# Key projection of a hybrid encoder layer on scaled tokens, with the shift added afterwards

**Profiler page.** The page is one execution under the profiler, slowest core; times in us unless marked ns, Lnnn a source line. Parts: engine busy times, 40 slices in busy tenths (PEclk is TensorE's granted clock), DMA queues, the critical chain, the costliest instruction groups (busy, mean ns, idle before and its releaser), DMA issues.

```text
span 464.0 us, 8700 instructions; the slowest of 8 cores (454.8 to 464.0 us)
## 1 busy us (share of the span) xinstructions
PE 441.6 (95%) x3286; PEld 395.5 (85%) x3286; DVE 311.2 (67%) x763; ACT 160.0 (34%) x404; POOL 43.3 (9%) x153
## 2 busy tenths in 40 slices
PE   7889999999999999799999999999999999999991
PEld 6657776996997887698888889989799999999991
DVE  2324345598877873787888478986787777777614
ACT  1524465731586541424343341101432222230003
POOL 0000010000010010000011010000322222230000
PEclk9879999999999999899999999999999999999997
DMA  7998999763798259487479859998378998888911
GB/s 174 287 314 251 282 343 328 253 248 136 238 298 305 97 204 289 191 273 287 181 233 348 279 168 335 304 311 295 114 274 260 342 307 287 277 280 287 292 61 47
DMA packets 25189, 116.91 MB, mean 252 GB/s; under 512 B 3174, under 2 KB 6808, under 8 KB 15548
## 3 DMA queue, kind: packets, MB, share of 16 engines
q1 hardware_dynamic: 19620, 97.88, 64.9%
q0 software_dynamic: 4656, 16.87, 10.5%
q10 hardware_dynamic: 872, 1.62, 1.0%
HBM read 114.16 MB, written 2.20 MB: 251 GB/s over the span
## 4 chain that ended last, share of the span: by engine, by line
PE 81%; DMA 7%; DVE 6%; DVEq 3%; ACT 1%; issue 1%; SPq 1%; ACTq 0%
PE ps L485 50%; DMA ada_panel<-in_w_ada 5%; PE ps L535 3%; DMA w_ring<-in_w_v 3%; PE ps L536 3%; PE ps L540 2%; DVEq L1167 2%; PE ps L649 2%; PE ps L650 2%; PE ps L651 2%; PE ps L566 2%; PE ps L499 1%; PE ps L672 1%; PE ps L701 1%; DVE ada_prod L1218 1%
## 5 line engine op out<-in xcount | busy, mean ns | idle before, releaser
L485 PE MATMUL ps<-x_then_h,w_ring 128*128 128x136 f32 (+2 forms) x736 | 99.7, 292 | 0.0
L485 PEld LDWEIGHTS ps<-x_then_h,w_ring 128*128 128x128 f32 x736 | 92.0, 189 | 7.1 <-issue 4.0
L485 PE MATMUL ps<-h,w_ring 128*128 128x136 f32 x672 | 78.1, 279 | 0.3 <-ACT u_rows L1137 0.3
L485 PEld LDWEIGHTS ps<-h,w_ring 128*128 128x128 f32 x672 | 77.9, 190 | 0.5 <-ACT u_rows L1137 0.5
L1218 DVE CUSTOM_DVE_ANT_0 ada_prod<-ada_ring,silu_bc 128x1024 f32<-128x1024 f32 x48 | 58.6, 1221 | 6.0 <-DMA ada_ring<-in_w_adaT 4.2
L485 PE MATMUL ps<-ffn_act,w_ring 128*128 128x134 f32 x352 | 40.5, 277 | 0.0
L485 PEld LDWEIGHTS ps<-ffn_act,w_ring 128*128 128x128 f32 x352 | 40.4, 189 | 0.0
L414 POOL DMA_DIRECT2D ada_ring<-in_w_adaT x24 | 12.9, 538 | 260.8 <-DVEq L1222 199.1
L1137 ACT ACTIVATE u_rows<-ps,ffn_consts 128x136 f32<-128x136 f32 x44 | 16.3, 374 | 59.1 <-PE ps L485 57.2
L1112 ACT ACTIVATE squares<-residual 128x136 f32<-128x136 f32 (+1 forms) x16 | 5.0, 316 | 64.4 <-DVEq L1554 64.4
L535 PE MATMUL ps<-w_key_hi,h_hi 128*128 128x512 f32 x56 | 25.0, 446 | 0.0
(11 more groups left out here) (348 smaller groups left out, 766.2 us busy)
## 6 DMA issues: line engine op xcount, KB each, us to landing
w_ring<-in_w_own SPq DMA_DIRECT2D x68, 1024.0 KB, 6.0
ada_ring<-in_w_adaT POOLq DMA_DIRECT2D x24, 512.0 KB, 7.4
ada_panel<-in_w_ada SPq DMA_DIRECT2D x7, 1024.0 KB, 7.4
x_then_h<-in_x SPq DMA_DIRECT2D x8, 528.0 KB, 9.9
w_ring<-in_w_v SPq DMA_DIRECT2D x8, 512.0 KB, 8.2
w_ring<-in_x_tok SPq DMA_DIRECT2D x8, 448.0 KB, 6.1
w_key<-in_w_k SPq DMA_DIRECT2D x3, 512.0 KB, 8.9
ada_gate_k<-in_w_adaT POOLq DMA_DIRECT2D x3, 512.0 KB, 10.5
```

Source lines behind the costliest of these rows:

```text
L485: last = mm(out, ring[:, s % NS, col:col + P], x, start=(k == 0), stop=(k == kts - 1))
```

**Old kernel.**

| what | before |
|---|---|
| median of 3 runs | 462.7 us |
| profiled execution, its own time | 465.93 us |
| its span, slowest core (all cores) | 464.0 us (454.8 to 464.0) |
| TensorE matmul busy | 441.6 us, 95% |
| VectorE / ScalarE / GpSimd busy | 311.2 / 160.0 / 43.3 us |
| chain that ended last | PE 81%, DMA 7%, DVE 6%, DVEq 3% |
| bytes by DMA, mean rate | 116.91 MB, 252 GB/s |
| GB/s in the first eight of 40 slices | 174, 287, 314, 251, 282, 343, 328, 253 |

**Reference program.**

```python
mod = jax.nn.silu(c) @ prm['w_ada'] + prm['b_ada']
sh1, sc1, g1, sh2, sc2, g2 = jnp.split(mod[:, None, :], 6, axis=-1)
h = x * (1 + sc1) + sh1
z = h @ prm['w_in']          # q_A k_A v_A q_B k_B v_B i_B f_B o_B gate_A gate_B
qa, ka, va, qm, km, vm, ig, fg, og, ga, gb = jnp.split(z, Z_OFFSETS, axis=-1)
...                          # attention, mLSTM (state over all earlier tokens), merge
x = layer_norm(ALPHA * x + g1 * (merged @ prm['w_out']), prm['ln1_w'], prm['ln1_b'])
h = x * (1 + sc2) + sh2
f, conv_new = conv_ffn(h, conv_buf, prm['w_up'], prm['b_up'], prm['conv_w'], prm['conv_b'], prm['w_down'])
x = layer_norm(ALPHA * x + g2 * f, prm['ln2_w'], prm['ln2_b'])
```

**Patch.** The first panels hold the scale half of w_ada alone, so the key stage works on x*(1+scale) without the shift. The shift is computed as VectorE dots: its rows of w_ada come as tiles of 512 KB, asked for behind each token tile, into four buffers, two of which are the unused halves of the panel buffers. SiLU(c) on all partitions, which the dots read, is made in the launch from an identity matrix (VectorE builds two diagonals, TensorE multiplies them by ones), in place of a transfer of 1 MB and a sigmoid on it. ScalarE adds the shift to the tokens that later products read; the keys of earlier tokens get shift @ w_k added once (eight products and one more on TensorE, seven additions on VectorE), and the gates get shift @ w_g as a bias. A few smaller things change with it: which semaphores count the late tiles, the order of the constants, and the number of warm-up products.

```diff
@@ -286,7 +286,8 @@
         ub = after("u_rows", [P, 4, 2 * MO])
         cv = after("conv_rows", [P, 4, CW])
         assert place["end"] <= o_kt_end
-        sg_tmp = at("sigmoid_c", [P, 2, D], o_kt)
+        dg = at("silu_diag", [P, 2, D], o_kt)
+        shk = after("shift_k", [P, 2, D])
         assert place["end"] <= o_kt_end
 
         ps = ctx.enter_context(nc.psum_tensor("ps", [P, 8, 512], F32))
@@ -294,19 +295,18 @@
...
-        g2_in = [sem(f"gate2_in{i}") for i in range(KT)]
+        sh_in = [sem(f"shift_in{i}") for i in range(4)]
+        g2_in = [sem(f"gate2_in_{name}") for name in ("key", "x", "rows")]
         x_in = [sem(f"x_in{i}") for i in range(KT)]
-        wk_in = [sem(f"wk_in{i}") for i in range(KT)]
+        wk_in = {i: sem(f"wk_in{i}") for i in (0, 1, 2, 4, 6)}
...
@@ -346,6 +346,12 @@
                 return g2x[:, n - 3, :]
             return g2r[0][:, n - 5, :] if n < 7 else g2r[1][:, :]
 
+        def shift_tile(i):
+            return shk[:, i % 2, :] if i % 4 < 2 else pan[:, i % 2, D:2 * D]
+
+        def late_group(n):
+            return (0, 3) if n < 3 else (1, 2) if n < 5 else (2, 3)
+
         KO_BANKS = (7, 6, 5, 4)
         PIECES = ((0, MO, 0), (MO, NO, 1))
         SAMPLE_BANKS = ((3, 7), (0, 5), (1, 6), (2, 4))
@@ -353,21 +359,23 @@
         @block.sync
         def _(sp):
             sp.dma_start(c2[:, :, :], io["c_cols"]).then_inc(S["c2_in"], 16)
-            for s in range(2):
-                sp.dma_start(pan[:, 0, s * D:s * D + D], io["w_ada1"][0][:, s * D:s * D + D]).then_inc(pan0_in[s], 16)
+            sp.dma_start(ident[:, :], io["ident"]).then_inc(S["mask_in"], 16)
             for k in range(KT):
                 wait(sp, S["pan_used"], k - 1)
-                if k == 1:
-                    sp.wait_ge(pan0_in[1], 16)
-                if k:
-                    sp.dma_start(pan[:, k % 2, :], io["w_ada1"][k]).then_inc(pan_in[k % 2], 16)
+                sp.dma_start(pan[:, k % 2, 0:D], io["w_ada1"][k]).then_inc(pan_in[k % 2], 16)
                 if k < 2:
                     sp.dma_start(wk[:, k, :], io["w_k"][:, k, :]).then_inc(wk_in[k], 16)
                 elif k % 2 == 0:
                     sp.dma_start(wk[:, k:k + 2, :], io["w_k"][:, k:k + 2, :]).then_inc(wk_in[k], 16)
-                sp.dma_start(xh[:, k, :], io["x"][:, k, :]).then_inc(x_in[k], 16)
-            for s in range(2):
-                sp.dma_start(sbc[:, s, :], io["c_bc"][:, s, :]).then_inc(c_in[s], 16)
+                if k == 0:
+                    sp.dma_start(xh[:, 0, 0:J0 * P], io["x"][:, 0, 0:J0 * P]).then_inc(x_in[0], 16)
+                    sp.dma_start(xh[:, 0, J0 * P:], io["x"][:, 0, J0 * P:]).then_inc(S["late_in"], 16)
+                else:
+                    sp.dma_start(xh[:, k, :], io["x"][:, k, :]).then_inc(x_in[k], 16)
+                    wait(sp, S["shd_used"], k - 4)
+                    sp.dma_start(shift_tile(k - 1), io["w_adaT"][k - 1]).then_inc(sh_in[(k - 1) % 4], 16)
+            sp.wait_ge(S["shd_used"], KT - 4)
+            sp.dma_start(shift_tile(KT - 1), io["w_adaT"][KT - 1]).then_inc(sh_in[3], 16)
...
                 wait(pool, S["ada_used"], ada_freed(q))
+                if q in (1, 3):
+                    pool.wait_ge(S["shd_used"], (KT - 1, KT)[q // 2])
                 pool.dma_start(ada[:, ADA_SLOT[q], :], io["w_adaT"][i * KT + m]).then_inc(ada_in2[ADA_SLOT[q]], 16)
...
             def ada_panel(k):
 
-                if k:
-                    pe.wait_ge(pan_in[k % 2], 16 * ((k + 1) // 2))
+                pe.wait_ge(pan_in[k % 2], 16 * (k // 2 + 1))
                 for c in range(KT):
-                    if k == 0 and c % 4 == 0:
-                        pe.wait_ge(pan0_in[c // 4], 16)
                     r = slice(32 * (c % 4), 32 * (c % 4) + 32)
-                    last = mm(ps[r, 0, 0:2 * P], scp[:, c, :], pan[:, k % 2, 2 * P * c:2 * P * (c + 1)], start=(c < 4), stop=(c >= 4),
+                    last = mm(ps[r, 0, 0:P], scp[:, c, :], pan[:, k % 2, P * c:P * (c + 1)], start=(c < 4), stop=(c >= 4),
                               skip_group_check=True)
                 last.then_inc(S["pan_used"], 1)
 
             def ada_turn(k):
 
                 pe.wait_ge(S["asm_rdy"], k + 1)
+                mm(ps[:, 0, P:P + 2], asm[:, k % 2, 0:P], sel2[:, :], start=True, stop=True, skip_group_check=True).then_inc(S["at_rdy"], 1)
+
+            def silu_rows(s):
+
+                pe.wait_ge(S["dg_rdy"], s + 1)
                 for i in range(2):
-                    last = mm(ps[:, 0, 2 * P + 2 * i:2 * P + 2 * i + 2], asm[:, k % 2, i * P:(i + 1) * P], sel2[:, :], start=True, stop=True,
-                              skip_group_check=True)
-                last.then_inc(S["at_rdy"], 1)
+                    mm(ps[:, 4 + 2 * s + i, :], one1[:, :], dg[:, s, i * 512:i * 512 + 512], start=True, stop=True).then_inc(S["sb_rdy"], 1)
 
             pe.wait_ge(S["one_rdy"], 1)
             def constant(n):
 
                 for _ in range(n):
-                    mm(ps[:, 7, 0:P], one1[:, :], one1[:, :], start=True, stop=True)
-
-            constant(20)
+                    mm(ps[:, 1, 0:P], one1[:, :], one1[:, :], start=True, stop=True)
+
+            constant(9)
+            silu_rows(0)
+            silu_rows(1)
             pe.wait_ge(S["scp_rdy"], 1)
             ada_panel(0)
-            constant(3)
             pe.wait_ge(S["sel_in"], 16)
             ada_turn(0)
             constant(5)
...
                     if k == 0 and j == J0:
                         pe.wait_ge(S["h0_rdy"], 1)
+                        pe.wait_ge(S["sb_cp"], 4)
...
@@ -549,6 +561,19 @@
             for n in range(3):
 
                 wait(pe, S["kt_free"], n)
+                if n == 2:
+                    pe.wait_ge(S["shm_rdy"], KT)
+                    for k in range(KT):
+                        r = slice(32 * (k % 4), 32 * (k % 4) + 32)
+                        last = mm(ps[r, 0, NW:NW + 1], wg[:, k, :], mod[:, 0, k, 0:1], start=(k < 4), stop=(k >= 4), skip_group_check=True)
+                    last.then_inc(S["gshift_rdy"], 1)
+                    pe.wait_ge(S["shb_rdy"], 1)
+                    pe.wait_ge(S["kt_free"], 3)
+                    for k in range(KT):
+                        r = slice(32 * (k % 4), 32 * (k % 4) + 32)
+                        last = mm(ps[r, 3, :], scp[:, k, :], wk[:, k, :], start=(k < 4), stop=(k >= 4), skip_group_check=True)
+                    last.then_inc(S["ck_part"], 1)
+                    pe.wait_ge(S["hb_rdy"], KT)
                 for k in range(KT):
                     r = slice(32 * (k % 4), 32 * (k % 4) + 32)
                     last = mm(ps[r, n, 0:NW], wg[:, k, :], xh[:, k, n * NW:(n + 1) * NW], start=(k < 4), stop=(k >= 4), skip_group_check=True)
@@ -562,6 +587,8 @@
                         pe.wait_ge(S["gate_cp"], n + 1)
                         last = mm(ps[0:36, n, 0:NW], selg[:, :], gp[:, n * NW:(n + 1) * NW], start=True, stop=True)
                     last.then_inc(S["gate_rdy"], 1)
+                    pe.wait_ge(S["ck_cp"], 1)
+                    mm(ps[:, 3, :], asm[:, 0, 0:P], ktok[:, JT, :], start=True, stop=True).then_inc(S["ck_rdy"], 1)
...
             pe.wait_ge(S["kt_free"], JT)
+            pe.wait_ge(S["kc_rdy"], 1)
...
+            for i in range(2):
+                a.wait_ge(S["sb_rdy"], i + 1)
+                A(sbc[:, i // 2, i % 2 * 512:i % 2 * 512 + 512], ps[:, 4 + i, :], ACT.Copy).then_inc(S["sb_cp"], 1)
+
+            def shift_in(i):
+
+                a.wait_ge(S["shm_rdy"], i + 1)
+                a.wait_ge(S["hl_rdy"], i + 1)
+                a.wait_ge(S["hs_rdy"], i + 1)
+                A(xh[:, i, X_KV:TP], xh[:, i, X_KV:TP], ACT.Identity, bias=mod[:, 0, i, 0:1])
+                A(xh[:, i, TP:NX], xh[:, i, TP:NX], ACT.Identity, bias=mod[:, 0, i, 1:2]).then_inc(S["hb_rdy"], 1)
 
             for k in range(KT):
                 a.wait_ge(wk_in[k if k < 2 else k // 2 * 2], 16)
@@ -864,30 +903,43 @@
                 a.wait_ge(x_in[k], 16)
                 a.wait_ge(S["mod_rdy"], k + 1)
                 if k == 0:
-                    A(h_hi[:, 0, 0:J0 * P], xh[:, 0, 0:J0 * P], ACT.Identity, scale=mod[:, 1, 0, 0:1], bias=mod[:, 0, 0, 0:1]).then_inc(S["hh_rdy"], 1)
-                    A(h_hi[:, 0, J0 * P:], xh[:, 0, J0 * P:JT * P], ACT.Identity, scale=mod[:, 1, 0, 0:1], bias=mod[:, 0, 0, 0:1]).then_inc(S["h0_rdy"], 1)
+                    A(h_hi[:, 0, 0:J0 * P], xh[:, 0, 0:J0 * P], ACT.Identity, scale=mod[:, 1, 0, 0:1]).then_inc(S["hh_rdy"], 1)
+                    a.wait_ge(S["late_in"], 16)
+                    A(h_hi[:, 0, J0 * P:], xh[:, 0, J0 * P:JT * P], ACT.Identity, scale=mod[:, 1, 0, 0:1]).then_inc(S["h0_rdy"], 1)
                 else:
-                    A(h_hi[:, k % 2, :], xh[:, k, 0:JT * P], ACT.Identity, scale=mod[:, 1, k, 0:1], bias=mod[:, 0, k, 0:1]).then_inc(S["hh_rdy"], 1)
```

(113 more changed lines are left out.)

**Predicted.** It took TensorE to bound the key stage from about 34 us on, the panels' transfer before that. Terms: -10.5 + 4 + 0.5, about -6, giving 456.5 us, range 452.0 to 461.0.

**Effect.** Faster: a run takes 1.1% less time than it did.

| what | before | after |
|---|---|---|
| median of the timed runs | 463.89 us | 459.2 us |
| ratio, with its 95% interval | | 0.9894 (0.9867 to 0.9921) |
| profiled execution, its own time | 465.93 us | 459.2 us |
| its span, slowest core (all cores) | 464.0 us (454.8 to 464.0) | 457.3 us (453.4 to 457.3) |
| mean span of the eight cores | 459.35 us | 455.27 us |

The kernel is faster by 1.1%, about 4.9 us. Executions in which one die was granted a lower clock are left out of every median and ratio (two of five of the kernel after), and of the first four kernels of the experiments, which mostly ran so from 74.6 us on or later, the stages ahead of that are used.

What follows compares the result with a forecast made beforehand.

Steps and rivals of the forecast that it cites:

- TensorE sets the pace, and a step loses 0.67 us, 4.5 in all: Key stage from about 34 us on: halved panel and turn shorten each 6.52 us step by 0.67, over seven about 4.5.
- DMA carries 1.8 MB per 5.9 us: Key stage: transfer rate on which the forecast gain of 11 to 12 us depended; with 316 GB/s seen, 10.5 was counted.
- The second step falls from 12.2 to 6.5 us: Second key step: smaller panels, shift tiles behind tokens and both first panels asked for at once let it run without waiting.
- the forecast 10.5: Whole key stage: gain counted in the forecast from shorter steps, the second step and an earlier first product, in us.
- The first product starts 1.5 us sooner: Launch: smaller first transfers start the first key product about 1.5 us sooner, though four SiLU products come before it.
- 4 us are given back behind the keys, about 1 of them waiting: Behind the key steps, on TensorE's path: key correction plus about 1 us waiting for the last shifts, 4 us lost.
- Up to 1 us of the delayed row work may show: Row work: seven adds and late modulation tiles delay it past its 1.3 us slack; up to 1 us, 0.5 summed.
- The strongest way to the other side: Key steps: VectorE's dots set about 6.6 us a step, its adds hold row work 4 us more; 465 us, no own chance.

Runs made afterwards that it cites:

- the first four kernels of the experiments: Changed kernel with panels and turns doubled; shift tiles ahead of tokens; no SiLU rows; no key correction: gate products at 64.23, 63.92, 61.84, 61.67 us.

**Why the kernel got faster, and where the forecast was right or wrong.**

**The main cause.** The key stage ends 7.6 us sooner (mean of the eight cores: the gate products start at 60.58 us, 68.18 before), and 3.5 us of it are given back right behind it. Two things make 5.3 of the 7.6: TensorE's panel and turn are half as wide (0.57 and 0.12 us instead of 1.00 and 0.34), and fewer bytes stand ahead of each token tile (the panel has 512 KB instead of 1,024, and the shift's 512 KB are asked for behind the tokens). With TensorE's work alone put back the gate products started at 64.2 us; with the shift tiles alone asked for ahead of the tokens, at 63.9; with both, at 65.9, and that kernel was 0.4% slower than the one before (1.0039, 1.0010 to 1.0068), where the change as a whole is 1.1% faster. By these ratios the two are worth 1.45% of the time, 6.7 us (about 5 to 8.5 by their intervals, an estimate); the key stage alone shows 5.3. Without them the change is a small loss.

**"TensorE sets the pace, and a step loses 0.67 us, 4.5 in all": the first half was right, the sum too large.** A step that waits for nothing takes 5.83 us instead of 6.52. (Seven times 0.67 is 4.7, a slip of no weight.) But steps 3 to 7 gained 2.46 us, not 3.45 (five times 0.69), because in most cores one or more of them now wait for a panel's transfer. With panels and turns doubled, steps 2 to 7 took 6.49 us in nearly every core. The forecast made it a condition of its sum that DMA carries 1.8 MB per 5.9 us and did not price the case in between. A step moves 1,808 KB (panel, shift tile, key weights, tokens), which at 5.83 us asks for 317 GB/s; the slowest core shows, from 34 to 60 us, this (busy time by engine, TensorE's clock, DMA share, GB/s):

```profile
34.00:60.00 26.00, 25.77 (x155) 20.08 (x154) 21.02 (x39) 15.30 (x28) 0.68 (x1) 1.00 0.99 331
```

So the transfers keep up on average and leave no room: the changed key stage stands at both limits at once. The Trainium skill gives 358 GB/s as the HBM peak of each core of this chip (Perfetto Trace Analysis, section "Engine Utilization"); this core shows 331, with its DMA engines busy 99% of the time, so the trace stays below that figure.

**"The second step falls from 12.2 to 6.5 us": right for the core that was read, the slowest of the profiled execution, and too large for the kernel.** The second step of that core took 12.03 us by the starts of its products, and is 5.84 after. But it was the latest of eight at the end of the key stage (gate products at 71.12 us; mean 68.18, earliest 65.59). Its key stage did end 11.15 us sooner, a little more than the forecast 10.5; on the mean core it was 7.6. This is the term that was mis-sized: waits that scatter from core to core were read from the slowest core of one execution, which moreover took 465.93 us where the median run took 463.89. The profiled executions differ by 6.7 us, the timed runs by 4.9. The forecast of 456.5 us came within 2.7 of the measured 459.2 in part by luck: the gain of the key stage was forecast 2.9 us too large (10.5 against 7.6), and what is given back behind it 1.0 too large (4.5 with the row work, against 3.5).

**"The first product starts 1.5 us sooner": missed, and without effect.** It started 0.23 us later on average. The four SiLU products of 512 columns took 3.70 us in a core that had the full clock and 5.85 in one that had not, and the first panel waits behind them. But with these products left out, and the first product 1.6 us sooner, the gate products started no sooner (61.8 us, 60.6 with them and 61.7 in a second kernel with the same key stage). In the core whose chain of waits was followed, that chain went from one panel's transfer to the next: the transfers set the end of the first steps, and TensorE's time in the launch was free within that.

**"4 us are given back behind the keys, about 1 of them waiting": the size was nearly right, the split not.** It was 3.51 us. In the slowest core the new pieces are 1.93 and 1.05 us for the key correction (2.9 forecast), 0.31 for the shift's part of the gates, which the forecast left out, and 0.4 of waiting for VectorE (1 forecast); that is 3.7, a little more than the stage grew by, since the lengths of neighbouring products overlap. So the four last dots fit under TensorE's work but for 0.4 us. With the correction left out only 2.15 us came back: TensorE then waited 0.63 us for ScalarE's last shift instead of 0.22 for VectorE, so work and wait lay in part over each other.

**"Up to 1 us of the delayed row work may show" (half of it was in the sum): none did.** TensorE's own path was delayed as much as the row work, so the last exponential again ended 1.3 us ahead of its use.

**The strongest way to the other side, VectorE as the pace at 6.6 us a step, did not come about.** In the slowest core VectorE is busy for 9.77 of 12 us from 22 to 34 us, yet no wait of TensorE for it shows in steps 3 to 7 of any core.

**What stays open.** With both main parts put back, the key stage still ended 2.3 us sooner than before, in the first two steps (14.4 against 17.7 us) less a first product that was later by 1.3. Asking for both first panels at once was worth at most about half a microsecond in the changed kernel. The rest may be that a panel's products wait for half the bytes only, that tokens of the later steps are asked for sooner, or the clock; none of these was tried alone. Of the clock the traces show this much: in the kernel before, five cores fell to half clock in or behind a wait for a panel, and began the gate products at 69.1 us on average, the other three at 66.7; with both parts put back one core fell. At half clock a panel's products took 1.93 us in the slowest core, at the full clock 1.00 (chain of waits: start us, length us, what):

```profile
25.30 1.93 PE ps L499 x16
...
34.73 1.00 PE ps L499 x16
```

The cores that fell had mostly waited longest as well (2.1 to 3.1 us at one panel; one core waited 2.9 and did not fall), so what belongs to the wait and what to the clock is not separated.

The two parts taken alone are known less well than both together. The key stage of the changed kernel, run a second time in the kernel without the key correction, ended at 61.7 us instead of 60.6; by that one, TensorE's work alone is worth 2.6 us instead of 3.6, and the order of the bytes 2.3 instead of 3.3.

**What to carry to other kernels.**

Read a stage that waits for transfers from all cores, not from the slowest one: the gain of removing such a wait is its mean, plus what it does to the core that ends last. When compute is taken out of a stage that is near its transfer rate, count how many bytes a step needs at the new pace, and take off the part that turns into waits. Bytes that are needed late should be asked for behind those that are needed early, even when the total is the same: here that order alone was worth 2.3 to 3.3 us of a 60 us stage.

**What the runs showed of the hardware.**

In 14 of the 48 cores of the profiled executions that make SiLU rows in the launch, the full clock was granted only from 9.5 to 10.7 us on; in the others, in the kernel before and without the SiLU rows it came at 3.9 to 7.2 us. The warm-up products are the same in all these cores, and TensorE pauses ahead of the first SiLU product for 0.52 us in a core that got the clock late and 1.11 us in one that got it early, so the pause does not tell them apart. What does was not found; in the changed kernel the late clock costs about 2.1 us at the first key product (14.3 us in three cores against 12.3 in five), and nothing at the end of the key stage (gate products at 60.4 against 60.7). Where TensorE's work sets the pace it does cost: with panels and turns doubled, the two cores with the late clock began the gate products at 65.8 us, the other six at 63.7.

In the kernel before, five of eight cores fell to half clock in the launch or the first two steps, in stretches of 3.4 or 6.8 us (one core had both), and each fall came during a wait of 1.6 to 3.1 us for a panel's transfer or within 1.7 us of its end; a sixth core waited 2.9 us and did not fall. In the changed kernel one core of eight fell, for 3.4 us, at the end of a wait of 1.8.
